# Block 2's modulations summed on VectorE during block 1's feed-forward parts, with the partitions added by one-column products

## The chip, the cores and the metric

The kernel runs on one core of one Trainium2 chip. The metric is device time in microseconds (us) of the slowest core, here the only one. Five engines with queues of their own work on it and wait for each other by semaphores: TensorE (PE; its weight loads are listed apart as PEld), VectorE (DVE), ScalarE (ACT), GpSimd (POOL) and SyncE (SP), which here does nothing but issue DMAs. "PEclk" is the granted TensorE clock as a share of full speed.

## The reference

Two blocks follow each other. Block 1 is two layers (528 tokens, width 1024) that each end in a feed-forward part; block 2 works on block 1's output `x` and a context of 256 tokens, and starts from modulations that hang on two condition vectors alone, `c_2` (for x) and `c_ctx_2` (for the context):

```python
# block 1, the end of each layer
u = rms_norm(h, ln_ffn[l])
h = h + (silu(u @ w_ffn_gate[l]) * (u @ w_ffn_up[l])) @ w_ffn_down[l]
# block 2
mod_x = silu(c) @ w_ada + b_ada          # 1024 -> 6 * 1024
mod_c = silu(c_ctx) @ w_ada + b_ada
sh1, sc1, gt1, sh2, sc2, gt2 = split(mod_x, 6);  csh1, csc1, ... = split(mod_c, 6)
hc = rms_norm(ctx, norm_pre_mix) * (1 + csc1) + csh1      # the context, first
hx = rms_norm(x, norm_pre_mix) * (1 + sc1) + sh1
...                                                       # delta rule, Fourier branch, merge
x = x + gt1 * rms_norm(yx, norm_post_mix)
x = ffn_sublayer(x, sh2, sc2, gt2, ...)                   # ends in gt2 * rms_norm(y, norm_post_ffn)
```

Of the context's modulations only the shift and scale of the mixing part are used.

## The kernel before

**One stream of weights.** All weights lie in one array, `in_stream`, in the order in which `first_tasks` (L94) and `second_tasks` (L110) name them; `plan` cuts them into pieces, most of them 128 x 1024 numbers (512 KB). `weights_sync` (L427), the program of SP, loads piece after piece into a ring of three slots, `weights`; the load of piece i first waits until piece i-3 has left its slot. Most pieces are then split in two parts for TensorE's faster format: ACT writes `weights_hi` (`split_scalar`, L500), POOL writes `weights_lo` = weights - weights_hi (`split_pool`, L513), both three pieces ahead of their use, and a slot is free when `weights_lo` is written. A few kinds (`WHOLE`, the modulations among them) are used as they are; their slot is free when TensorE has used them.

**Block 1's feed-forward part.** A layer has 11 "up" steps of four pieces each: two for the gate half, two for the up half, 128 features a piece. `features_tensor` (L539) multiplies a piece in 48 products (hi x hi, hi x lo, lo x hi) into two of the eight PSUM banks, which are given out in turn. ACT applies Silu to the gate half (`middle_work`), VectorE multiplies the up half into it (`ffn_vector`, L2145), ACT makes `middle_hi` and POOL `middle_lo`. Then the "down" product runs over 2 x 11 pieces, and VectorE adds its tiles to `h`. Layer 0 takes 528 tokens, layer 1 only the 512 that are needed.

**Between the blocks.** `modulations_tensor` (L2237) begins when layer 1's feed-forward part has ended. The 12 modulation matrices (1024 x 512 each, key `("ada", i)`, four pieces a matrix, 48 pieces in all) are streamed past the two conditions as stationary operand (2 columns); VectorE adds the bias and collects `mod` (2 x 6144) on two partitions; 32 transposes bring it to `modT`, and 4 products with `ones` spread two gate rows over the partitions (`gated`). Meanwhile `modulations_scalar` (L2265) has stored `h` to DRAM, fetched bias and post-norm gains, and applied Silu to `cond`. `modulations_vector` (L2291) ends with a `memset` of `delta_out`. Only when all of that has ended does `inputs_scalar` (L2322) load `h` again for block 2's first norms. The helpers of L202 to L238 record every instruction, so the profile names operations by them: L202 matmul, L205 transpose, L208 activation, L211 tensor_tensor, L214 tensor_scalar, L217 scalar_tensor_tensor, L223 copy, L235 memset, L238 DMA.

## Time and profile before

| what | value |
|---|---|
| median of 3 runs | 4782.89 us (4776.24 to 4792.09) |
| the profiled execution | 4803.96 us, span 4802.5 us, mean PEclk 0.864 |
| PE busy | 3996.3 us (83%) |
| PEld busy | 3264.4 us (68%) |
| VectorE busy | 1402.6 us (29%) |
| ACT busy | 1366.9 us (28%) |
| POOL busy | 1287.6 us (27%) |

The busy shares are averages over stages with different limits. The profiled execution is 21 us (0.44%) above the median of the runs. The rows for the stages at hand stand in a section below.

### The profile page before, as it was taken

What the parts mean: (1) busy time and instruction counts of PE and PEld (TensorE: products, weight loads), DVE (VectorE), ACT (ScalarE), POOL (GpSimd) and SP (SyncE); (2) the same over time, 40 slices, a digit from 0 to 9 for tenths busy, and PEclk for the clock granted to TensorE, in tenths of its full rate; (3) what the DMA queues carried; (4) which work ended last, traced back from release to release, by engine and by line L of the source; (5) the groups of instructions that cost most, each with busy time, mean ns of one, the idle gap of its engine ahead of it and who ended that gap; (6) DMA issues with size and microseconds to landing.
All of it is one profiled execution on the core that took longest, in us unless ns stands there. A gap on an engine that the chain in (4) does not pass through costs nothing. (4 is left out here: it accounts for less than half of the span.)

```text
span 4802.5 us, 53063 instructions
## 1 busy us (share of the span) xinstructions
PE 3996.3 (83%) x22050; PEld 3264.4 (68%) x22050; DVE 1402.6 (29%) x2428; ACT 1366.9 (28%) x2297; POOL 1287.6 (27%) x1170
## 2 busy tenths in 40 slices
PE   5689879778998879879769998379899979796998
PEld 4477668768986667768759971147776765575776
DVE  1343234430001143235520000323333331124541
ACT  3223332333222222332332210322432331223222
POOL 3101021144543211022245540011123220333553
PEclk9778779888998877789889999678889979998999
DMA  5011111242222211111232226201000001231322
GB/s 174 22 36 38 34 56 52 65 138 67 89 84 79 67 33 40 40 60 54 86 112 89 93 91 211 75 17 32 18 19 20 24 13 58 79 97 48 92 92 75
DMA packets 141772, 320.37 MB, mean 67 GB/s; under 512 B 47833, under 2 KB 59481, under 8 KB 141273
## 3 DMA queue, kind: packets, MB, share of 16 engines
q1 hardware_dynamic: 122160, 278.72, 18.8%
q10 hardware_dynamic: 19372, 38.25, 2.3%
q8 instruction: 175, 2.87, 0.2%
q14 instruction: 65, 0.53, 0.0%
HBM read 287.71 MB, written 33.52 MB: 67 GB/s over the span
## 5 line engine op out<-in xcount | busy, mean ns | idle before, releaser
L211 POOL TENSOR_TENSOR weights_lo<-weights,weights_hi 128x1024 fp32r<-128x1024 f32 (+1 forms) x422 | 905.6, 2147 | 2287.1 <-ACT weights_hi L208 2287.1
L202 PE MATMUL psum<-uT_hi,weights_hi 128*128 128x264 f32 (+1 forms) x2816 | 874.7, 311 | 47.2 <-issue 20.0
L202 PE MATMUL psum<-uT_hi,weights_lo 128*128 128x264 f32 (+1 forms) x2816 | 856.2, 304 | 0.0
L202 PE MATMUL psum<-uT_lo,weights_hi 128*128 128x264 f32 (+1 forms) x2816 | 850.8, 302 | 0.0
L208 ACT ACTIVATE weights_hi<-weights 128x1024 fp32r<-128x1024 f32 (+1 forms) x422 | 404.4, 959 | 1072.3 <-PE psum L202 769.1
L202 PEld LDWEIGHTS psum<-uT_hi,weights_hi 128*128 128x128 f32 x2816 | 593.2, 211 | 84.1 <-issue 53.0
L202 PEld LDWEIGHTS psum<-uT_hi,weights_lo 128*128 128x128 f32 x2816 | 593.7, 211 | 0.0
L202 PEld LDWEIGHTS psum<-uT_lo,weights_hi 128*128 128x128 f32 x2816 | 592.3, 210 | 0.0
L202 PE MATMUL psum<-hT,weights 128*128 128x512 f32 (+1 forms) x736 | 267.8, 523 | 7.0 <-DVE hT L211 6.0
L202 PE MATMUL psum<-weights_hi,middle_hi 128*128 128x512 f32 (+1 forms) x572 | 227.2, 397 | 11.2 <-POOL middle_lo L211 11.2
L202 PE MATMUL psum<-weights_hi,middle_lo 128*128 128x512 f32 (+1 forms) x572 | 226.7, 396 | 0.0
L202 PE MATMUL psum<-weights_lo,middle_hi 128*128 128x512 f32 (+1 forms) x572 | 226.3, 396 | 0.0
L202 PEld LDWEIGHTS psum<-hT,weights 128*128 128x128 f32 x736 | 140.9, 194 | 125.0 <-issue 117.4
L202 PE MATMUL psum<-weights_hi,uT_hi 128*128 128x512 f32 (+3 forms) x384 | 145.6, 379 | 67.1 <-POOL uT_lo L211 35.5
L208 ACT ACT_TABLE_LOAD x120 | 154.0, 1283 | 107.6 <-PE psum L202 61.3
L211 DVE TENSOR_TENSOR middle_work<-middle_work,psum 128x528 f32<-128x528 f32 (+1 forms) x44 | 30.6, 696 | 489.3 <-PE psum L202 489.3
L202 PE MATMUL psum<-u2T_hi,weights_hi 128*128 128x512 f32 x352 | 140.7, 400 | 14.6 <-POOL weights_lo L211 7.5
L202 PE MATMUL psum<-qkT 32*128 32x512 f32 (+8 forms) x432 | 140.4, 459 | 6.2 <-issue 2.0
L202 PE MATMUL psum<-weights_hi,uT_lo 128*128 128x512 f32 (+3 forms) x384 | 145.2, 378 | 0.0
L202 PE MATMUL psum<-weights_lo,uT_hi 128*128 128x512 f32 (+3 forms) x384 | 144.3, 376 | 0.0
L214 POOL TENSOR_SCALAR delta_r_k<-head_ktok,column 128x128 f32<-128x128 f32 x96 | 56.0, 605 | 318.3 <-PE psum L202 318.3
L202 PE MATMUL psum<-u2T_lo,weights_hi 128*128 128x512 f32 x352 | 139.1, 395 | 0.0
(420 smaller groups left out, 6801.5 us busy)
## 6 DMA issues: line engine op xcount, KB each, us to landing
weights<-in_stream SPq DMA_DIRECT2D x443, 512.0 KB, 3.6
scratch_gate<-yT SPq DMA_DIRECT2D x32, 264.0 KB, 2.2
gate<-scratch_gate SPq DMA_DIRECT2D x32, 264.0 KB, 3.5
scratch_h<-h ACTq DMA_DIRECT2D x16, 512.0 KB, 5.2
weights<-in_stream SPq DMA_DIRECT2D x64, 128.0 KB, 3.0
scratch_gate<-yT SPq DMA_DIRECT2D x32, 256.0 KB, 2.1
gate<-scratch_gate SPq DMA_DIRECT2D x32, 256.0 KB, 3.5
h<-scratch_h ACTq DMA_DIRECT2D x12, 512.0 KB, 5.0
```

Source lines behind the costliest of these rows:

```text
L202: return self.engine.matmul(*a, **k) if self.engine else SILENT
L208: return self.engine.activation(*a, **k) if self.engine else SILENT
L211: return self.engine.tensor_tensor(*a, **k) if self.engine else SILENT
L214: return self.engine.tensor_scalar(*a, **k) if self.engine else SILENT
```

## The change

The 12 modulation matrices leave block 2's part of the stream. Each is cut into four pieces of 256 x 512 (still 512 KB), 48 in all, and these are placed behind the pieces of block 1's up steps: two behind each step, four behind the last step of a layer, so that layer 0 carries matrices 0 to 5 and layer 1 matrices 6 to 11. `k.ahead(i)` replaces `i + AHEAD` in all places where ACT and POOL split ahead, and passes over the new pieces. `cond` gets its Silu in the setup, bias and post-norm gains come as small constants in columns.

`ada_vector` multiplies a piece's two 128 x 512 halves by the conditions (one number per partition) and adds them up in `ada_sums`: the first by one tensor_scalar, then seven scalar_tensor_tensor for each matrix and condition, over a ring of three sums. Matrices 0 to 3 have two conditions, the others one: 16 sums and 128 instructions, 8 in each of layer 0's steps 0 to 7, 4 in its steps 8 and 9 and in layer 1's steps 0 to 9, 8 in step 10 of either layer. They stand ahead of the step's two multiplies. A sum still has 128 partitions to be added: `ada_reduce_tensor` does that with products of one column (`ones[:, 0:1]`, moving) by 128 columns of the sum (stationary), 8 or 4 products a matrix, 64 in all, before the next step's products, and for the last matrix of each layer between "up" and "down". `ada_reduce_vector` adds the bias and writes `mod`, now 128 x 48 x 2 in columns.

What stays between the blocks: five 128 x 8 operations on VectorE, one transpose of the two gate columns to 16 rows, 16 products with a column of the identity that spread them over the partitions, the copies to `gated` and the `memset`.

```diff
-SHIFT1, SCALE1, SHIFT2, SCALE2 = range(4)
+SHIFT1, SCALE1, GATE1, SHIFT2, SCALE2, GATE2 = range(6)
+ADAS, ADA_PARTS, UPS = 12, 4, D_FF // MIX
+def ada_pieces(l, i):
+    a = l * ADAS // DEPTH + i // 2
+    parts = range(ADA_PARTS) if i == UPS - 1 else range(i % 2 * ADA_PARTS // 2, (i % 2 + 1) * ADA_PARTS // 2)
+    return [(a, q) for q in parts]
+def ada_ended(l, i):
+    return [a for a, q in ada_pieces(l, i) if q == ADA_PARTS - 1] if i >= 0 else []
 def first_tasks():
-        tasks += [(("up", l, i), D, 512) for i in range(D_FF // MIX)]
+        for i in range(UPS):
+            tasks += [(("up", l, i), D, 512)] + [(("ada", a, q), D // ADA_PARTS, 512) for a, q in ada_pieces(l, i)]
 def second_tasks():
-    tasks = [(("ada", i), D, 512) for i in range(12)]
-    tasks += [(("ab",), D, P)]
+    tasks = [(("ab",), D, P)]
...
     def used(self, i):
+        if self.pieces[i][0][0] == "ada":
+            return self.at("ada_sums", i)
...
 def setup_scalar(k):
+    ac.activation(c["cond"][:, :, :], c["cond"][:, :, :], ACT.Silu).then_inc(*k.up("cond", 0))
...
+def ada_vector(k, f, a, q):
+    ve, i = k.ve, k.index[("ada", a, q), 0]
+    w = k.raw(i).rearrange("p (k c) -> p k c", k=2)
+    ve.wait_ge(*k.at("cond", 0))
+    ve.wait_ge(*k.landed(i))
...
+    for x in range(2):
+        for who in ada_conditions(a):
+            sums, scalar = ada_sum(f, a, who), k.c["cond"][:, 2 * q + x, who:who + 1]
+            if q == 0 and x == 0:
+                ins = ve.tensor_scalar(sums, w[:, x, :], scalar, None, ALU.mult)
+            else:
+                ve.wait_ge(*k.at("ada_sums", a, q, x - 1, who) if x else k.at("ada_sums", a, q - 1, 1, who))
+                ins = ve.scalar_tensor_tensor(out=sums, in0=w[:, x, :], scalar=scalar, in1=sums, op0=ALU.mult, op1=ALU.add)
+            ins.then_inc(*k.up("ada_sums", a, q, x, who))
+def ada_reduce_tensor(k, f, a):
...
+    pe.wait_ge(*k.at("ada_sums", k.index[("ada", a, ADA_PARTS - 1), 0]))
+    for b in range(4):
+        for who in ada_conditions(a):
+            ins = pe.matmul(k.view(key, P, 2 * b + who, 2 * b + who + 1), ada_sum(f, a, who)[:, b * P:(b + 1) * P],
+                            k.c["ones"][:, 0:1], start=True, stop=True)
 def ffn_tensor(k, f):
     for i in range(D_FF // MIX):
+        for a in ada_ended(l, i - 1):
+            ada_reduce_tensor(k, f, a)
         for x in k.parts(("up", l, i)):
             features_tensor(...)
+    for a in ada_ended(l, UPS - 1):
+        ada_reduce_tensor(k, f, a)
 def ffn_vector(k, f):
     for i in range(D_FF // MIX):
+        for a in ada_ended(l, i - 1):
+            ada_reduce_vector(k, a)
+        for where in ada_pieces(l, i):
+            ada_vector(k, f, *where)
         for x in (2, 3):
...
 def modulations_tensor(k, s):
-    for i in range(12):
-        tokens_tensor(k, ("ada", i), lambda kt, first, rows: (c["cond"][:, kt, 0:2],), [(0, 0, 2)])
...
+    pe.transpose(k.view(key, 2 * KD, 0, P), c["gate_columns"][:, :], c["ident"][:, :]).then_inc(*k.filled(key))
...
+            for b in range(4):
+                at = n * KD + 4 * x + b
+                ins = pe.matmul(k.view(key, P, b * P, (b + 1) * P), c["ident"][0:2 * KD, at:at + 1].to_broadcast([2 * KD, P]),
+                                c["gate_rows"], start=True, stop=True)
 def modulations_scalar(k, s):
-    ac.dma_start(s["mod"][:, :], t["k_b_ada"])
-    ac.dma_start(s["post"][:, :], t["k_post"])
-    ac.activation(c["cond"][:, :, :], c["cond"][:, :, :], ACT.Silu)
```

VectorE at the start of layer 0's feed-forward part, before (`gained_ffn` is the end of the norm ahead of it, `middle_work` the multiply of step 0):

```order
L211 TENSOR_TENSOR gained_ffn_185<-psum,gain_ffn 128x512 [waits u_lo,filled_1]
L211 TENSOR_TENSOR gained_ffn_185<-psum,gain_ffn 128x512 [waits u_lo,filled_2]
L211 TENSOR_TENSOR gained_ffn_185<-psum,gain_ffn 128x512 [waits u_lo,filled_3]
L211 TENSOR_TENSOR middle_work_188<-middle_work_188,psum 128x528 [waits filled_0,read_4]
L211 TENSOR_TENSOR middle_work_188<-middle_work_188,psum 128x528 [waits filled_2,read_6]
```

The same place on VectorE after (line numbers are 17 higher there; `landed_2` and `landed_0` are slots of the weights' ring):

```order
L228 TENSOR_TENSOR gained_ffn_190<-psum,gain_ffn 128x512 [waits u_lo,filled_3]
L231 TENSOR_SCALAR ada_sums_194<-weights,cond 128x512 [waits landed_2]
L231 TENSOR_SCALAR ada_sums_194<-weights,cond 128x512
L234 SCALAR_TENSOR_TENSOR ada_sums_194<-weights,cond,ada_sums_194 128x512 [waits ada_sums] x2
L234 SCALAR_TENSOR_TENSOR ada_sums_194<-weights,cond,ada_sums_194 128x512 [waits ada_sums,landed_0]
L234 SCALAR_TENSOR_TENSOR ada_sums_194<-weights,cond,ada_sums_194 128x512 [waits ada_sums] x3
L228 TENSOR_TENSOR middle_work_193<-middle_work_193,psum 128x528 [waits filled_0,read_4]
L228 TENSOR_TENSOR middle_work_193<-middle_work_193,psum 128x528 [waits filled_2,read_6]
```

Eight instructions on two newly landed pieces now stand between the norm and the first multiply.

TensorE at the border between up steps 1 and 2 of layer 0, before (all products of pieces):

```order
L202 MATMUL psum<-uT_hi,weights_hi 128x264
L202 MATMUL psum<-uT_hi,weights_lo 128x264
L202 MATMUL psum<-uT_lo,weights_hi 128x264
L202 MATMUL psum<-uT_hi,weights_hi 128x264 [waits read_4,weight_lo]
L202 MATMUL psum<-uT_hi,weights_lo 128x264
L202 MATMUL psum<-uT_lo,weights_hi 128x264
```

The same border on TensorE after:

```order
L219 MATMUL psum<-uT_hi,weights_hi 128x264
L219 MATMUL psum<-uT_hi,weights_lo 128x264
L219 MATMUL psum<-uT_lo,weights_hi 128x264
L219 MATMUL psum<-ones,ada_sums_194 128x1 [waits ada_sums,read_4]
L219 MATMUL psum<-ones,ada_sums_194 128x1 x7
L219 MATMUL psum<-uT_hi,weights_hi 128x264 [waits read_6,weight_lo]
L219 MATMUL psum<-uT_hi,weights_lo 128x264
```

Eight one-column products have come in between, with a bank of their own, so that the next piece waits for the bank after.

TensorE between the blocks, before, from the last modulation piece on:

```order
L202 MATMUL psum<-weights,cond 2x512
L205 MATMUL psum<-ident,mod 128x2 [waits read_3,read_4]
L205 MATMUL psum<-ident,mod 128x2 x31
L202 MATMUL psum<-mod,ones 128x512 [waits gate_row,read_5]
L202 MATMUL psum<-mod,ones 128x512 [waits read_6]
L202 MATMUL psum<-mod,ones 128x512 [waits gate_row,read_7]
L202 MATMUL psum<-mod,ones 128x512 [waits read_0]
L205 MATMUL psum<-ident,normed_ctx 128x128 [waits normed,read_7,read_1,o_cleared,filled_0]
```

And after, from layer 1's last "down" product on (`cos` is the place that `gate_rows` lies over):

```order
L219 MATMUL psum<-weights_lo,middle_hi 128x512
L222 MATMUL psum<-ident,gate_columns 16x128 [waits gate_columns,read_7]
L219 MATMUL psum<-cos,ident 128x128 [waits read_0,read_7]
L219 MATMUL psum<-cos,ident 128x128 x3
L219 MATMUL psum<-cos,ident 128x128 [waits read_1]
L219 MATMUL psum<-cos,ident 128x128 x3
L219 MATMUL psum<-cos,ident 128x128 [waits read_2]
L219 MATMUL psum<-cos,ident 128x128 x3
L219 MATMUL psum<-cos,ident 128x128 [waits read_3]
L219 MATMUL psum<-cos,ident 128x128 x3
L222 MATMUL psum<-ident,normed_ctx 128x128 [waits normed,read_2,read_4,o_cleared,filled_3]
```

The 192 products of the modulation pieces and the 32 transposes are gone from this place; one transpose and 16 products stand there instead.

## Rows read from the trace of the kernel before

**Rows 1.** Busy time by stretch: us, each engine (instructions), PEclk, DMA share, GB/s.

```profile
1110.00:1371.00 261.00, 258.08 (x2104) 257.42 (x2103) 15.50 (x22) 70.78 (x89) 132.05 (x66) 0.99 0.28 87
2520.00:2774.00 254.00, 251.15 (x2093) 250.17 (x2092) 15.15 (x22) 70.09 (x89) 132.95 (x66) 1.00 0.29 90
2896.00:3022.00 126.00, 100.67 (x232) 18.41 (x232) 12.29 (x20) 1.41 (x3) 0.00 (x0) 0.91 0.70 217
```

**Rows 2.** Waits of layer 1's up steps: total us, times, longest us.

```profile
DVE middle_work L211 <- PE psum L202: 241.5, 22, 22.0
```

**Rows 3.** Timeline between the blocks: start us, us, engine, operation, idle before, releaser.

```profile
2894.36 0.69 DVE L211 TENSOR_TENSOR h<-h,psum 128x512 f32<-128x512 f32 x1 [0.71 <-PE psum L202]
...
2901.67 0.27 ACTq L238 DMA_DIRECT2D mod<-in_k_b_ada  x1
...
3011.92 0.24 DVE L217 SCALAR_TENSOR_TENSOR scales<-modT,gain_pre_mix 128x8 f32<-128x8 f32 x2
...
3020.71 0.69 DVE L223 COPY gated<-psum 128x512 f32<-128x512 f32 x1 [2.72 <-PE psum L202]
...
3022.20 3.47 DVE L235 MEMSET delta_out<- 128x4096 f32 x1 [0.80 <-issue]
3025.75 1.80 ACTq L238 DMA_DIRECT2D h<-scratch_h  x4
```

**Rows 4.** Timeline of TensorE: small products, two records for each call.

```profile
3320.24 0.38 PE L202 MATMUL psum<-delta_new,delta_r_k 128*128 128x128 f32 x2
3320.46 0.39 PE L202 MATMUL psum<-delta_state,delta_qh 128*128 128x128 f32 x2
```

**Rows 5.** Timeline of TensorE: two stretches of small products and their ends.

```profile
2022.96 0.60 PE L205 MATMUL psum<-ident,score_ab 128*128 128x128 f32 x4
...
2027.34 0.45 PE L202 MATMUL psum<-uT_hi,weights_hi 128*128 128x256 f32 x1
...
2062.45 0.61 PE L205 MATMUL psum<-ident,score_ab 128*128 128x128 f32 x4
...
2064.26 0.36 PE L202 MATMUL psum<-uT_hi,weights_hi 128*128 128x256 f32 x1
2064.46 0.28 PE L202 MATMUL psum<-uT_hi,weights_lo 128*128 128x256 f32 x1
```

**Rows 6.** Busy time and PEclk behind those two stretches, columns as in rows 1.

```profile
2028.00:2030.00 2.00, 2.00 (x11) 2.00 (x11) 1.25 (x2) 0.68 (x2) 0.00 (x0) 0.50 0.00 0
2064.00:2067.00 3.00, 3.00 (x27) 3.00 (x27) 0.00 (x0) 0.56 (x1) 0.00 (x0) 1.00 0.32 127
```

**Rows 7.** Timeline of ACT and its DMA queue in the setup.

```profile
11.46 0.45 ACTq L238 DMA_DIRECT2D gain_dn<-in_c_gain_dn  x1
...
44.70 1.28 ACT L208 ACT_TABLE_LOAD   x1
```

**Rows 8.** Timeline of the feed-forward parts' borders (start of layer 0's, "up" to "down").

```profile
1106.82 0.59 PE L202 MATMUL psum<-uT_hi,weights_hi 128*128 128x264 f32 x1 [3.96 <-POOL uT_lo L211]
...
2764.37 2.40 POOL L211 TENSOR_TENSOR weights_lo<-weights,weights_hi 128x1024 fp32r<-128x1024 f32 x1
...
2770.14 0.50 PE L202 MATMUL psum<-weights_hi,middle_hi 128*128 128x512 f32 x1 [2.85 <-POOL middle_lo L211]
```

**Rows 9.** Groups of VectorE by form: count, busy us, mean ns of one, idle before.

```profile
L217 DVE SCALAR_TENSOR_TENSOR head_conv_q<-head_raw_q,conv_qkv,head_conv_q 128x511 f32<-128x511 f32 x16 | 12.0, 751 | 0.6
L214 DVE TENSOR_SCALAR head_conv_q<-head_raw_q,conv_qkv 128x512 f32<-128x512 f32 x8 | 3.8, 479 | 10.2 <-ACT head_raw L208 10.2
```

**Rows 10.** Timeline of POOL and VectorE: one add beside a POOL instruction, one without.

```profile
970.17 2.41 POOL L211 TENSOR_TENSOR branch_lo<-yT,branch_hi 128x1056 fp32r<-128x1056 f32 x1 [0.17 <-ACT branch_hi L208]
970.28 2.85 DVE L211 TENSOR_TENSOR merged<-merged,part 128x528 f32<-128x528 f32 x1
...
980.12 0.71 DVE L211 TENSOR_TENSOR merged<-merged,part 128x528 f32<-128x528 f32 x1
```

**Rows 11.** DMA issues of the weights: count, KB each, us from issue to landing.

```profile
weights<-in_stream SPq DMA_DIRECT2D x443, 512.0 KB, 3.6
```

## What the change will do to the time

> **What bounds the kernel now.** I read the busy time by stretch first, for the two stages that the change touches: where modulations are to go, and where they come from. In the up steps of block 1's feed-forward parts TensorE is busy 258.08 of 261 us in layer 0 and 251.15 of 254 us in layer 1, at 0.99 and 1.00 of full clock, while VectorE works 15 us of each and POOL 132 to 133 [rows 1]. The waits say the same from VectorE's side: its 22 multiplies of layer 1 wait 241.5 us in all for TensorE's products [rows 2]. So those stages last as long as TensorE's queue does: an instruction more on TensorE lengthens them, one more on VectorE only if somebody comes to wait for it. One step is 258.08/11 = 23.5 us in layer 0 and 251.15/11 = 22.8 in layer 1, a piece 5.7 to 5.9.
>
> Between the blocks it is the other way. From 2896 to 3022 TensorE passes 192 products and little else, 16 DMA engines are busy 0.70 of the time at 217 GB/s, and POOL does nothing at all [rows 1]. No other work of the kernel lies beside that: the timeline shows the last add to `h` at 2894.36, ending at 2895.05, and block 2's load of `h` issued at 3025.75, once the `memset` has ended [rows 3]. These 130.7 us are on the path as a whole.
>
> **The change part by part.**
>
> *The stage between the blocks.* What is left after the last add to `h`: five 128 x 8 operations of VectorE at 0.24/2 = 0.12 us [rows 3], 0.6; the transpose and its copy, 0.5 by the same small rows; 16 products. A call with f32 operands and a 128-column stationary leaves two records, and two such calls start 0.22 us apart, so a record is 0.11 us (two begin at 3320.24, the next two at 3320.46) [rows 4]; I use 0.112. 32 records make 3.6 us at full clock and 7.2 at half. Then a gated copy of 0.69, the 0.80 of issue ahead of the `memset`, and its 3.47 [rows 3]. The store of `h` runs beside this: ACT goes on 6.6 us after the last add, at 2901.67 [rows 3], ahead of VectorE's end. Sum 0.6 + 0.5 + 3.6 + 0.7 + 0.8 + 3.5 = 9.7, with 0.6 for hand-overs that no row shows 10.3; at half clock 13.9. So 120.4 to 116.8 us go. TensorE comes out of layer 1's products at full clock and pauses only for the small operations, so it is nearer to the upper end, and I take **-119**. The load of weights for block 2's first pieces was hidden behind this stage and still is, since it now lies beside the "down" products.
>
> *One-column products.* 64 calls, of which those of the last matrix of each layer (4 + 4) fall between "up" and "down", where TensorE waits 2.85 us for POOL anyway [rows 8]. The other 56 calls are 112 records x 0.112 = 12.5 us, on TensorE's path. Each of their ten places also breaks a row of wide products: the first wide product after small ones starts its successor 0.20 us later where full pace has 0.12 (2064.26 to 2064.46) [rows 5], so some 0.08 on either side, 0.15 a place, 1.5 in all. Together **+14.1**. If a call with one moving column needs one record, it is 6.3 us; if the clock is at half, it is 2 x 12.5 + 1.5 = 26.5.
>
> *VectorE's sums.* By the nearest forms, a tensor_scalar of 128 x 512 is 0.479 us and a scalar_tensor_tensor 0.751 [rows 9]: 16 x 0.479 + 112 x 0.751 = 92 us, all beside TensorE. Does a step have room? At most 8 x 0.751 = 6.0, the two multiplies 2 x 0.69 = 1.4, and what POOL takes from VectorE. That last is a thing that the trace shows: an add of two SBUF operands took 2.85 us when POOL's instruction (2.41) had begun 0.11 us earlier, and 0.71 without one [rows 10]. At worst VectorE stands still for all of POOL's 132.05/11 = 12.0 us in a step. 6.0 + 1.4 + 12.0 = 19.4 of 23.5 us: it fits with 4.1 to spare, in layer 1 (mostly 4 sums a step) with more. The cost is **0**; without that cover it would be VectorE's whole 92 us.
>
> The Trainium skill ("SBUF — State Buffer", section "Who interferes with whom") says that a VectorE instruction with two SBUF inputs contends with a GpSimd one that reads SBUF, and that whichever issues first keeps the pair of ports until it has ended. The row agrees for POOL first; the other order, in which POOL is held, no row here shows, and it is the second rival.
>
> *Loads.* SP's queue now holds 24 more pieces in each feed-forward part, in a ring of three. Behind a load that waits for `ada_sums` stand the loads of later up pieces. A step of six loads, each 3.6 us to landing [rows 11], is 21.6 us even if no two overlapped, under 22.8; and the splits run three pieces, 17 us, ahead of TensorE. Tracing one step: the slot of piece 3 goes to the next step's first piece some 8 us into the step, so that lands at about 12, 11 us before TensorE needs it; the pieces behind the two modulation pieces land at about 16 and 22, needed at 28 and 34. Cost 0 in the steps. At step 10 four modulation pieces stand ahead of the "down" pieces, so the first of those lands about 12 us into the step, and POOL's last chain (a split of 2.40 us, `middle_lo`, the next split [rows 8]) slides a little: TensorE's 2.85 us become longer by 0.5 to 1 a layer. **+1.5**, at least 0, and at most 6 if all of VectorE's eight sums of a step hold POOL (8 x 0.75) ahead of one border.
>
> *Start of layer 0's part.* VectorE's first sums come in where TensorE waits 3.96 us for POOL's last `uT_lo` [rows 8]; one or two of them may hold POOL by 0.75 each. **+1**, 0 to 2.
>
> *Setup.* Two more DMA issues on ACT at 0.48 (issue to issue a little over the 0.45 of the row), a change of function table at 1.28 [rows 7], the Silu and its hand-over 0.3: **+2.6** if all is on the path, 1 if the DMAs are covered.
>
> *Sum*: -119 + 14.1 + 2.6 + 1.5 + 1 = -99.8. Against the profiled execution's own 4803.96 that is 4704. The profiled execution lies 21 us over the median of the runs, 0.44%, which I take for a difference between executions and not for one of these stages; from the median of 4782.89 the forecast is **4683**. Its own range, from the ends of the terms: the stage 1.4 better to 2.2 worse, products 8 better to 5 worse (in one or two places half clock), setup 1.6 better, borders 2.5 better to 5 worse, and 8 us either way for the run-to-run spread of the median: 4668 to 4700.
>
> **The rivals.** *The clock falls at each reduction.* A stretch of small products of 4.4 us (2022.96 to 2027.34) was followed by 0.50 of the clock, that is 1.2 GHz, in 2028 to 2030; one of 1.8 us (2062.45 to 2064.26) was followed by full clock [rows 5, 6]. Layer 0's longest reduction is 16 records, 1.8 us, the others 0.9, so the trace speaks against it, but these products have one moving column and not 64 or 128. If the clock falls, half speed for 2 to 4 us after each of ten places costs 1 to 2 us each, 10 to 20 in all: 4693 to 4703, about 4699. The Trainium skill ("TensorE: Matmul & The Clock Gate", section "HAM oscillation — how this bites in real kernels") describes a kernel that falls back to the lower clock in every turn of its loop, because the engine idles between groups of products; here the products wait for sums that were ready some 5 us before, so I don't expect those pauses.
>
> *POOL is held by VectorE* where POOL's chain is what TensorE waits for: at two borders from "up" to "down" up to 5.5 us each, which gives +11, 4694. In the steps POOL has room: 12.0 + 8 x 0.75 = 18 of 23.5 us.
>
> *The ring of three slots starves TensorE: slower than before.* With two modulation pieces of six in the ring, and freed by VectorE alone, the loads could come too late for the splits. If each of the 48 pieces puts its 3.6 us of landing [rows 11] on TensorE's path, that is 173 us against a gain of 100: 4856. It decides from 100/48 = 2.1 us a piece on. Against it: the DMA engines are busy only 0.28 and 0.29 in these stages [rows 1], and traced through, the tightest load lands 11 us early. For it: three slots are few, and VectorE may be held as above.
>
> *It brings nothing on balance*: about 2 us a piece are lost in the same way, or something hidden behind the emptied stage takes the place of its products (the store of `h`, gone after 6.6 us, can't), so the time stays at about 4783.
>
> **How the numbers follow.** The forecast has a chance of 0.74, the fallen clock 0.12, POOL held 0.06, starving 0.05, nothing on balance 0.03. The range is 4664 to 4712: it holds the forecast's own range and the second and third case, and leaves out the last two and some of the first's tails. A measurement of this kernel can tell about 0.3% (14 us) from no change. The first three cases are faster by more than that, as is a part of the small cases: faster 0.92, same 0.03, slower 0.05.
>
> **What would show it.** In the profile after: the last add to `h` and the load of `h` 9 to 14 us apart; the up steps of layers 0 and 1 longer by about 9 and 5 us (72 and 40 records), with TensorE's clock at 0.99 and no new waits of TensorE for `weights_lo`, `ada_sums` or a landing; sums of 0.48 and 0.75 us on VectorE, up to 3 where POOL is at work; VectorE's multiplies still waiting for TensorE. Records of the one-column products that are 0.22 us apart or more, or a PEclk under 0.95 in the up steps, speak for the first rival; a pause over 4 us ahead of "down" for the second; idle TensorE ahead of each second piece for the third. I am wrong if a stage that neither block shows as touched (setup, block 2's norms) is longer by more than 3 us.

## The result, and the profile after

The changed kernel takes 4670.0 us in the median of 4 runs (4668.33 to 4677.71) where the kernel before took 4779.57 in 4 runs (4774.98 to 4792.09). The ratio is 0.9754, with a 95% interval of 0.9731 to 0.9776: some 110 us by the medians, 118 by the ratio (107 to 129). The forecast was 100 us off a median of 4782.89, 4683 us in a range of 4664 to 4712. The median lies in that range; the ratio times the median of before is 4662, 2 us under its lower end. So the gain is larger than forecast, by 10 to 18 us.

The profiled execution after has 4670.68 us. Busy time by stretch: layer 0's and layer 1's up steps, and what is left between the blocks (us, each engine's busy time with its instructions, PEclk, DMA share, GB/s):

```profile
1108.00:1375.00 267.00, 264.87 (x2177) 264.78 (x2176) 99.71 (x101) 72.08 (x89) 131.80 (x66) 1.00 0.40 132
2510.00:2766.00 256.00, 253.93 (x2139) 253.37 (x2138) 78.66 (x72) 71.32 (x89) 132.75 (x66) 1.00 0.42 138
2886.00:2900.00 14.00, 7.13 (x33) 6.66 (x33) 6.01 (x10) 1.09 (x2) 0.00 (x0) 0.57 0.38 151
```

Against [rows 1], VectorE is busy 79 to 100 us in the up steps, not 15, and TensorE is as dense as before at full clock. The 126 us of streaming have become 14. The timeline between the blocks, in place of [rows 3]:

```profile
2885.81 0.69 DVE L228 TENSOR_TENSOR h<-h,psum 128x512 f32<-128x512 f32 x1 [0.71 <-PE psum L219]
...
2886.79 0.27 PE L222 MATMUL psum<-ident,gate_columns 128*16 128x128 f32 x1 [1.03 <-DVE gate_columns L228]
...
2887.43 6.87 PE L219 MATMUL psum<-cos,ident 16*128 16x128 f32 x32 [0.37 <-DVE cos L240]
...
2894.84 1.09 ACT L225 ACTIVATE gated<-psum 128x512 f32<-128x512 f32 x2 [24.59 <-DMA scratch_h<-h]
2895.83 3.47 DVE L252 MEMSET delta_out<- 128x4096 f32 x1 [0.80 <-issue]
2899.38 1.78 ACTq L255 DMA_DIRECT2D h<-scratch_h  x4
```

From the end of the last add (2886.50) to the load of `h` it is 12.9 us. The 32 records of the spreading products take 6.87 us: TensorE is at half clock there (0.57 in the stretch), so the dearer of the two prices holds, though it came out of layer 1 at full clock.

A reduction on TensorE in layer 0, and the borders from "up" to "down" and into the up steps (answering [rows 8]):

```profile
1104.02 0.59 PE L219 MATMUL psum<-uT_hi,weights_hi 128*128 128x264 f32 x1 [4.12 <-POOL uT_lo L228]
...
1153.21 0.28 PE L219 MATMUL psum<-uT_lo,weights_hi 128*128 128x264 f32 x1
1153.33 1.84 PE L219 MATMUL psum<-ones,ada_sums 128*128 128x1 f32 x16
1155.03 0.37 PE L219 MATMUL psum<-uT_hi,weights_hi 128*128 128x264 f32 x1
1155.24 0.29 PE L219 MATMUL psum<-uT_hi,weights_lo 128*128 128x264 f32 x1
...
1371.91 0.95 PE L219 MATMUL psum<-ones,ada_sums 128*128 128x1 f32 x8
1375.00 0.41 PE L219 MATMUL psum<-weights_hi,middle_hi 128*16 128x512 f32 x1 [2.13 <-POOL middle_lo L228]
```

Eight calls are 16 records and occupy 1.70 us, from 1153.33 to 1155.03, so 0.106 a record, with 0.09 more on the first wide product: 0.11 with everything. Inside the up steps no clock falls, in either profile of the changed kernel. Ahead of "down" TensorE waits 2.13 us for POOL, not 2.92, since the last reduction's 0.95 lie in the same gap. Behind that gap the clock does fall, to 0.50 for some 3 us:

```profile
1376.00:1379.00 3.00, 3.00 (x8) 2.12 (x7) 0.00 (x0) 0.00 (x0) 1.28 (x1) 0.50 0.27 30
1380.00:1383.00 3.00, 3.00 (x14) 2.42 (x14) 0.00 (x0) 0.00 (x0) 0.00 (x0) 1.00 0.07 26
```

It does so at layer 0's border in nine of ten profiles of kernels with the new stream, and in two of six with the old one, where there is no reduction; at layer 1's in seven of ten and four of six. Layer 0's "down" part lasts 154.0 to 154.6 us with that fall and 152.7 to 153.1 without, so it costs 1 to 1.5 us, which is not in the lengths of the up steps given below.

What waits in layer 0's up steps (total us, times, longest), where a starving ring would show:

```profile
DVE middle_work L228 <- PE psum L219: 124.0, 22, 16.1
DVE ada_sums L234 <- DMA weights<-in_stream: 30.8, 16, 3.4
ACT weights_hi L225 <- DMA weights<-in_stream: 19.0, 12, 4.3
PE psum L219 <- POOL middle_lo L228: 2.1, 1, 2.1
```

VectorE's multiplies still wait for TensorE, as in [rows 2]. ACT now waits for landings 12 times, at most 4.3 us, which is swallowed by the three pieces that it works ahead; TensorE waits only at the border.

To see where the rest went, the two kernels were profiled a second time. The table has the lengths of stages in us, from the starts of the same instructions in each profile (columns 1 and 2: before; 3 and 4: after).

| stage | before | before, second | after | after, second |
|---|---|---|---|---|
| start to the first scores | 148.3 | 146.9 | 148.4 | 148.7 |
| layer 0: up steps | 253.2 | 253.2 | 261.0 | 261.1 |
| layer 1: last rope statistics to last output statistics | 628.4 | 608.6 | 612.4 | 607.2 |
| layer 1: up steps | 257.3 | 257.3 | 260.8 | 261.8 |
| last add to last DMA of the load of `h` | 132.7 | 130.7 | 14.9 | 13.8 |
| block 2: last delta output to end of merge | 370.7 | 370.8 | 366.8 | 366.6 |
| block 2: last part ("down2") | 128.7 | 128.7 | 125.6 | 125.7 |

The stage between the blocks gives 117 to 118, the up steps cost 7.9 and 4.0. The 21 us by which the first profile of before lay over the median sit in layer 1's mixing, and the second profile (4771.9 us) doesn't have them. But two stages of block 2 that the change does not touch are 4.1 and 3.1 us shorter, in each pair of profiles alike.

One more stage that the change does not touch is shorter, and the table leaves it out: layer 0's mixing, from the last rope statistics to the output statistics. It lasts 702.6 to 706.9 us in the six profiles with the old stream that are reported here (704.5 in the mean) and 695.2 to 705.5 in the ten with the new one (698.7). In one stretch of it the clock falls at least twice in all six and in only two of the ten. The same instructions in the second profiles of before and after:

```profile
836.00:891.00 55.00, 54.39 (x437) 52.52 (x436) 36.35 (x88) 14.62 (x24) 7.96 (x4) 0.91 0.16 52
```

```profile
834.30:885.00 50.70, 50.09 (x438) 48.21 (x436) 35.89 (x88) 14.32 (x24) 7.78 (x4) 1.00 0.17 56
```

Why the clock falls there in the one and not in the other was not tried.

### The profile page after: what moved, and what is told of

It is laid out like the page before. It is cut to its first block and busy times, and to the rows that moved or that the text cites. A ratio compares the mean times of both kernels' runs of the same rounds, so it can differ in the third digit from the quotient of the medians.

```text
span 4669.2 us, 53085 instructions
## 1 busy us (share of the span) xinstructions
PE 3883.7 (83%) x21979; PEld 3246.5 (70%) x21979; DVE 1552.2 (33%) x2556; ACT 1368.8 (29%) x2298; POOL 1284.7 (28%) x1170
## 5 line engine op out<-in xcount | busy, mean ns | idle before, releaser
L228 DVE TENSOR_TENSOR h<-h,psum 128x512 f32<-128x512 f32 (+1 forms) x36 | 24.7, 686 | 387.0 <-PE psum L219 387.0
L234 DVE SCALAR_TENSOR_TENSOR ada_sums<-weights,cond,ada_sums 128x512 f32<-128x512 f32 x112 | 127.5, 1166 | 71.5 <-DMA weights<-in_stream 70.2
```

The costliest lines, as they stand in the source:

```text
L228: return self.engine.tensor_tensor(*a, **k) if self.engine else SILENT
L234: return self.engine.scalar_tensor_tensor(*a, **k) if self.engine else SILENT
```

## The experiments

**The changed kernel and the kernel before, once more.** No edit.

> The changed kernel once more, for a second profile. Theory 1 (the gain is the stage between the blocks, 118 us by the two profiles, less the products and the borders; what else differs between the two profiles is the clock, which falls differently from execution to execution): 4665 to 4680 us; layer 1's stretch from the first rope statistics to the last output statistics, 612 us in the first profile against 628 before, may come out anywhere from 605 to 630. Theory 2 (the reductions shift the ring of PSUM banks by three in layer 1, and that makes layer 1's mixing faster by about 10 us): the stretch is again 609 to 615.

> The kernel before, unchanged, for a second profile. Five profiles of kernels with the changed stream have layer 1's stretch from the last rope statistics to the last output statistics at 607 to 619 us; the one profile of before has it at 628. Theory 1 (the clock falls differently from execution to execution): this one lands at 605 to 622 and the whole at 4775 to 4785. Theory 2 (the ring of PSUM banks stands three banks further in layer 1 after the change, and that is worth about 15 us there): 624 to 632 again.

Measured: 4668.53 us (4660.74 to 4672.57) and 4779.6 (4769.34 to 4798.95). Layer 1's stretch is 607.2 after and 608.6 before: theory 2 falls, the 20 us of the first profile were one execution's. The row for most of that stretch in the first profile of before, and the one in the second:

```profile
1984.00:2346.00 362.00, 295.58 (x2015) 272.96 (x2014) 152.19 (x277) 107.60 (x196) 63.69 (x30) 0.84 0.15 50
```

```profile
1974.00:2325.00 351.00, 282.42 (x2017) 260.16 (x2015) 151.54 (x277) 107.10 (x196) 63.66 (x30) 0.89 0.15 51
```

The same instructions, at a clock of 0.84 and of 0.89: where TensorE is busy with small products, the clock falls differently in each execution.

**The ring of PSUM banks alone.** In the kernel before:

```diff
 def ffn_tensor(k, f):
+    if l == 0:
+        for _ in range(3):
+            k.turn("main", range(8))
     pe.wait_ge(*k.at("middle_lo", l, KF - 1))
```

> The kernel before with one thing of the change alone: behind layer 0's up steps the ring of PSUM banks is moved on by three, as the reductions move it, so that layer 1's mixing uses the banks that it uses after the change; nothing is computed differently. Theory 1: the same time as before, 4775 to 4785, the stretch 605 to 630. Theory 2: the stretch at 607 to 615 and 10 to 17 us faster, 4763 to 4770.

Measured: 4780.25 us, ratio 0.9994 (0.9982 to 1.0006), layer 1's stretch 612.5. The shifted ring is worth nothing that can be seen, and block 2's two stages stay at 370.7 and 128.8.

**The price of the one-column products**, from below and from above. One product of 8 columns in place of 4 or 8 products of one, and every product twice:

```diff
-    for b in range(4):
-        for who in ada_conditions(a):
-            ins = pe.matmul(k.view(key, P, 2 * b + who, 2 * b + who + 1), ada_sum(f, a, who)[:, b * P:(b + 1) * P],
-                            k.c["ones"][:, 0:1], start=True, stop=True)
+    ins = pe.matmul(k.view(key, P, 0, 8), ada_sum(f, a, 0)[:, 0:P], k.c["ones"][:, 0:8], start=True, stop=True)
```

> Each reduction is cut to one product of 8 columns, 2 records in place of 16 or 8 (the other modulations are left out). 92 records fewer on TensorE's path. Theory of the sum: 92 x 0.112 = 10.3 us faster than the changed kernel, about 4660. Rival 1 (the clock falls at reductions): 20 to 30 faster, 4640 to 4650.

```diff
-    for b in range(4):
+    for b in (0, 1, 2, 3) * 2:
```

> Every one-column product is made twice: 112 records more outside the gaps, 16 more in them. Theory of the sum: 12.5 us slower than the changed kernel, about 4683, the up steps of layers 0 and 1 longer by 8.1 and 4.5, the clock still 0.99 or more. Rival 1: layer 0's reductions are now 32 records, 3.6 us; if the clock falls behind them, it is 2 to 10 us more.

Measured: 4656.39 us with one product (4650.82 to 4657.76), 12 to 14 under the changed kernel; its up steps last 254.0 and 257.5 us. 62 records fewer in layer 0 are 7.0 us, 30 fewer in layer 1 are 3.3 to 4.3: 0.11 a record, as the sum had it. The first rival's 20 to 30 are excluded.

Twice as many give 4685.36 us (4678.79 to 4696.31), 15 to 17 slower. Layer 1's up steps take 265.2, 3.4 to 4.4 more, which is the price of 40 records. Layer 0's take 276.7, 15.6 more, where 72 records are 8.1. The timeline of one place and the clock behind it show the other 7.5:

```profile
1147.86 3.63 PE L219 MATMUL psum<-ones,ada_sums 128*128 128x1 f32 x32
1151.35 0.37 PE L219 MATMUL psum<-uT_hi,weights_hi 128*128 128x264 f32 x1
```

```profile
1148.00:1149.50 1.50, 1.50 (x17) 1.50 (x15) 0.70 (x1) 0.63 (x2) 0.00 (x0) 1.00 0.66 177
1149.50:1152.00 2.50, 2.50 (x22) 2.50 (x22) 0.48 (x2) 0.96 (x2) 2.41 (x2) 0.95 0.26 107
1152.00:1155.00 3.00, 3.00 (x16) 3.00 (x15) 3.00 (x4) 0.00 (x0) 1.23 (x1) 0.50 0.24 33
1155.00:1165.00 10.00, 10.00 (x83) 10.00 (x83) 2.97 (x5) 1.65 (x3) 2.41 (x1) 0.99 0.17 56
```

Behind 3.5 us of one-column products the clock is 0.50 (1.2 GHz) from about 1152 to 1155, with 16 products started where 25 would be at full clock. The rows show TensorE busy all the time. The clock falls in this way behind all four places with 32 records. So the first rival's mechanism exists; it does not act in the changed kernel's up steps, whose longest reduction is 16 records. Behind 32 records it costs 7.5/4 = 1.9 us a place, near the upper end of the 1 to 2 that the prediction gave it.

**VectorE's sums made narrow**, with all waits and loads kept:

```diff
-    ins = ve.scalar_tensor_tensor(out=sums, in0=w[:, x, :], scalar=scalar, in1=sums, op0=ALU.mult, op1=ALU.add)
+    ins = ve.scalar_tensor_tensor(out=sums[:, 0:32], in0=w[:, x, 0:32], scalar=scalar, in1=sums[:, 0:32], op0=ALU.mult, op1=ALU.add)
```

> The 112 added products on VectorE work on 32 of 512 columns (the rest of the sums is left out), so VectorE's 127 us on them shrink to about 20, with all waits and loads as they are. Theory of the sum (VectorE's sums cost nothing): 0 to 2 us faster than the changed kernel, 4668 to 4672. Rival 2 (POOL is held by VectorE where TensorE waits for it): up to 11 faster, 4659.

Measured: 4662.31 us (4650.32 to 4672.44), a median 6 to 8 lower with an interval that covers the changed kernel's; by stages, the up steps last 261.1 and 261.9 us, as in the changed kernel. VectorE's time on these products falls in layer 0 from 73.6 to 32.0 us (the expectation had it fall to a sixth), and the up steps don't move: VectorE's sums cost nothing. Their groups in layer 0, in the changed kernel (count, busy us, mean ns of one, idle before) and in this one:

```profile
L234 DVE SCALAR_TENSOR_TENSOR ada_sums<-weights,cond,ada_sums 128x512 f32<-128x512 f32 x70 | 73.6, 1096 | 31.2 <-DMA weights<-in_stream 30.8
```

```profile
L234 DVE SCALAR_TENSOR_TENSOR ada_sums<-weights,cond,ada_sums 128x32 f32<-128x32 f32 x70 | 32.0, 504 | 45.3 <-DMA weights<-in_stream 45.0
```

In the changed kernel one takes 1096 ns where the form alone is 751 [rows 9], some 24 us more in all, which I put down to POOL's 132 us of work in this stage: a fifth of the bound. The instruction that opens a sum was priced at 479 ns [rows 9] and takes far longer:

```profile
L231 DVE TENSOR_SCALAR ada_sums<-weights,cond 128x512 f32<-128x512 f32 x10 | 16.2, 1656 | 6.5 <-DMA weights<-in_stream 6.5
```

Both together leave VectorE's 100 busy us well inside the stage. POOL is hardly held in turn: its splits take 2408 ns in this stage, 2392 before.

**The sums behind the multiplies**, to bring the starving ring about:

```diff
 def ffn_vector(k, f):
-        for where in ada_pieces(l, i):
-            ada_vector(k, f, *where)
         for x in (2, 3):
...
+        for where in ada_pieces(l, i):
+            ada_vector(k, f, *where)
```

> The changed kernel with a step's sums placed behind its two multiplies on VectorE, not ahead. Their pieces then keep two of the three slots until the step's end. Traced through: the next step's second piece is loaded some 8 us later, lands at about 33 us where TensorE needs it at 28. Third rival of the prediction, brought about by this: 4 to 8 us of waiting in each of 22 steps, 90 to 170 us slower than the changed kernel, 4760 to 4840. If three slots are enough even so: 4670.

Measured, in a single run: 4861.1 us, 191 more than the changed kernel and 21 above the upper end of what was expected. The up steps last 352.6 and 333.6 us, 91.5 and 72 longer. Waits of layer 0's up steps, and on the timeline the first wait of TensorE for the sums:

```profile
ACT weights_hi L225 <- DMA weights<-in_stream: 131.7, 30, 11.3
PE psum L219 <- DVE ada_sums L234: 29.1, 5, 6.3
PE psum L219 <- POOL weights_lo L228: 19.8, 5, 4.2
```

```profile
1170.65 3.54 PE L219 MATMUL psum<-ones,ada_sums 128*128 128x1 f32 x16 [6.26 <-DVE ada_sums L234]
```

ACT's 19 us of waiting for landings have become 132. TensorE waits 49 us in ten places, and after such a wait 16 records take 3.54 us, not 1.84: half clock. At the border to "down" it waits 7.25 us for the sums and 7.70 for POOL, where the changed kernel waits 2.13. The rest of the 91, some 30 us, I put down to the lower clock (0.87 over the stage). Two effects of the order are mixed here. In 29.1 of the 49 us a reduction waits for sums that VectorE, by its program's order, now begins only when the step's products have ended; that would happen with any number of slots. Only the other 19.8, the waits for POOL's splits behind ACT's late pieces, are the starving ring of the third rival. So the ring does starve TensorE with this order, and with the sums ahead of the multiplies three slots are enough; how much of the 191 us the ring alone makes was not separated.

**Where block 2's tensors lie.** In both kernels, a gap of b bytes ahead of all of block 2's tensors:

```diff
 def second_layout(k, sp):
+    sp.take("shift", [P, b // 4])
     s["gated"] = [None, sp.take("gated_1", [P, D])]
```

> The kernel before with all of block 2's tensors 64 bytes further on in SBUF, nothing else. In the profiles of before, 87 to 88 products of 512 columns begin in 20 us of block 2's merge; in those of the changed kernel, 90, at the same clock of 1.00 and with the same waits. The one thing found that differs is where the stationary operands lie: 64 bytes off a multiple of 128 before, on one after. Address theory: the merge from the last delta output to the last copy falls from 370.7 to 366.7 us and the last part from 128.7 to 125.6, 7 us faster than before, about 4773. Rival (something else of the change, or chance): 370.7 and 128.7 again.

> The changed kernel with all of block 2's tensors 64 bytes further on, nothing else. Address theory: the two stretches go back to 370.7 and 128.7 us, 7 us slower than the changed kernel, about 4676. Rival: 366.6 and 125.6 as in the changed kernel.

> The kernel before with block 2's tensors 448 bytes further on, which is where the change puts them; nothing else. 64 bytes back in the changed kernel's favour cost it 4 + 3 us (370.5 and 128.8), but 64 bytes in the kernel before gained nothing (371.5 and 128.9), so a multiple of 128 is not the rule. Address theory: at the changed kernel's own addresses the merge takes 366.7 and the last part 125.6 us, 7 us faster than before. Rival (the addresses matter only together with something else of the change, the bank ring for one): 370.7 and 128.7.

> The kernel before with block 2's tensors 192 bytes further on. The slow cases lie at 192, 0 and 192 bytes over a multiple of 256, the fast one at 128, as weights_hi and weights_lo do; of 512 the fast one lies at 384, this one at 128. If 256 is what counts: 366.7 and 125.6, 7 us faster than before. If 512 is: 370.7 and 128.7. A shift of 64 would tell nothing more.

| kernel | stationary operands, bytes over a multiple of 256 | merge, us | last part, us |
|---|---|---|---|
| before | 192 | 370.7 | 128.7 |
| before, 64 further (4783.09 us) | 0 | 371.5 | 128.9 |
| before, 192 further (4775.54 us) | 128 | 366.9 | 125.7 |
| before, 448 further (4779.89 us) | 128 | 365.6 | 125.3 |
| after | 128 | 366.6 | 125.7 |
| after, 64 further (4675.97 us) | 192 | 370.5 | 128.8 |

The change's new constants (`mod`, `scales`, bias and gains in columns) moved everything behind them, block 2's tensors by 448 bytes and block 1's by 800; no kernel here moves block 1's alone. Block 2's shift alone makes the 7 us: the kernel before has them with nothing but the shift, the changed kernel loses them with 64 bytes. The groups of TensorE in the last part show what becomes faster (count, busy us, mean ns), in the second profile of before and in the kernel before with 448 bytes:

```profile
L202 PE MATMUL psum<-weights_hi,middle_lo 128*128 128x512 f32 x156 | 61.7, 396 | 0.0
```

```profile
L202 PE MATMUL psum<-weights_hi,middle_lo 128*128 128x512 f32 x174 | 67.7, 389 | 0.0
```

And the merge, 20 us each at full clock, in the second profiles of before and after:

```profile
4103.00:4123.00 20.00, 20.00 (x88) 16.10 (x87) 1.38 (x2) 4.16 (x5) 11.34 (x6) 1.00 0.28 81
```

```profile
3999.60:4019.60 20.00, 20.00 (x90) 16.54 (x89) 1.38 (x2) 4.37 (x6) 10.93 (x6) 1.00 0.30 89
```

Products of 512 columns start about every 0.227 us in place of 0.233 there, by their starts on the timeline, with TensorE busy throughout in both. In whole runs 7 us of 4780 stay under what these could tell (ratios 0.9994 with 448 bytes and 0.9993 with 192, intervals 0.0043 and 0.0034 wide); the stages tell it. Whether what counts is the address as such, or that it is the same offset as that of `weights_hi` and `weights_lo` (128 bytes over a multiple of 256), wasn't tried.

**The path that is left between the blocks.** The load of `h` ahead of the gated copies:

```diff
 def modulations_scalar(k, s):
     ac.wait_ge(*k.at("h_stored", "mid"))
+    for i, first, rows in tiles_of(DEPTH - 1):
+        ac.dma_start(s["h"][0:rows, i, :], t["scratch_h"][first:first + rows, :]).then_inc(*k.up("h_loaded", step=16))
 def inputs_scalar(k, s):
-    for i, first, rows in tiles_of(DEPTH - 1):
-        ac.dma_start(h[0:rows, i, :], t["scratch_h"][first:first + rows, :]).then_inc(*k.up("h_loaded", step=16))
```

> The changed kernel with the load of h issued as soon as its store has landed, ahead of the gated copies and without waiting for the spreading products and the memset. In the profile of the changed kernel the store has landed at 2894.8 and the load is issued at 2899.4, so 4 to 5 us faster than the changed kernel if only the 16 products, copies and memset are on this path: 4663 to 4666. If the load is not what comes late next (the rival), no difference.

Measured: 4654.78 us (4651.09 to 4666.93); the load's last DMA is issued 10.3 us after the last add begins, not 13.8 to 14.9. The 4 us are the edit's; the median's 14 are more than the stages show.

Then, on top of that, each tile of `h` stored behind its own last add, and the reductions of matrices 8 to 11 and the gate's spreading moved behind layer 1's end:

```diff
 def modulations_scalar(k, s):
-    for mark in residual_marks(k, "down", DEPTH - 1):
-        ac.wait_ge(*mark)
-    store_residual(k, "mid", DEPTH - 1)
+    for i, first, rows in tiles_of(l):
+        for nb in range(2):
+            ac.wait_ge(*k.emptied(("down", l, nb, "tile", i)))
+        ac.dma_start(t["scratch_h"][first:first + rows, :], k.h[0:rows, i, :]).then_inc(*k.up("h_stored", step=16))
 def modulations_tensor(k, s):
+    for a in range(8, ADAS):
+        pe.wait_ge(*k.at("ada_sums", k.index[("ada", a, ADA_PARTS - 1), 0]))
...
```

> The changed kernel with three edits: each tile of h is stored when its last add has ended, the load of h follows at once, and the reductions of the last four matrices move from layer 1's up steps into the time behind the last add, where TensorE waits some 38 us for the context's norm; the spreading of the gates moves behind them. Expected: load 4 to 5 earlier, the store another 3 to 4, 24 records on TensorE's path fewer, 2.7 and 0.15 for each of three places: 10 to 12 us faster than the changed kernel, 4657 to 4660. If VectorE's reading of the late sums holds up the norm of x: 5 faster.

> The kernel with early store and load and four late reductions once more, with more rounds: by the stages of its first profile (load of h 9 to 10 us earlier than in the changed kernel, layer 1's up steps 2 us shorter) 4657 to 4662; its first profile lost 14 us in the delta rule's stretch, which the change does not touch and which should come back to 650 to 656.

Measured: 4662.46 us the first time (4659.44 to 4682.2), 2 above what was expected, 4653.23 with five rounds (4648.08 to 4676.1), ratio to before 0.9728 (0.9702 to 0.9755). The timeline of the second:

```profile
2881.78 4.50 ACTq L255 DMA_DIRECT2D scratch_h<-h  x4
...
2884.98 4.46 PE L219 MATMUL psum<-ones,ada_sums 128*128 128x1 f32 x32
2885.18 0.69 DVE L228 TENSOR_TENSOR h<-h,psum 128x512 f32<-128x512 f32 x1 [0.70 <-PE psum L219]
...
2888.69 1.78 ACTq L255 DMA_DIRECT2D h<-scratch_h  x4
```

The load starts 2.8 us after the last add ends (12.9 in the changed kernel) and the late reductions run beside the store. Layer 1's up steps are 2 us shorter (259.1). By stages that is 11 to 12 us under the changed kernel, by the median 15 to 17, though the intervals of the two ratios overlap. The delta rule's stretch, which lost 14 us in the first profile (667.9), is 648.9 in the second: again one execution's clock.

## Why the prediction was right or wrong

| term | forecast, us | measured, us |
|---|---|---|
| stage between the blocks | -119 | -117 to -118 |
| one-column products, borders, start of layer 0's part | 14.1 + 1.5 + 1 = 16.6 | 7.9 + 4.0 = 11.9 |
| setup | +2.6 | +0.9 |
| VectorE's sums | 0 | 0 |
| loads in the steps | 0 | 0 |
| stages that the change does not touch | 0 | -7.2 |
| sum | -99.8 | some -112 |

*The stage* came out within 2 us, by another way than the likeliest: the spreading products ran at half clock, and hand-overs took less.

*The products* were right per record (0.11). What was too dear were the places around them. The 0.15 at each of ten breaks was a price from products of 128 columns [rows 5]; a reduction shows 0.106 a record within and 0.09 behind it, which the 0.112 a record already holds. And the border and the start of layer 0's part were put at +2.5. At layer 0's border the reduction fills 0.8 us of a wait that was there before, and at the start TensorE waits 4.12 us, not 3.96. Together that is 4.7 us of the miss.

*The setup*: the prediction put all of its new instructions on the path. The first scores begin at 147.4 us in the mean of six profiles with the old setup (146.4 to 148.3) and at 148.3 in the mean of ten with the new one (147.0 to 149.2): +0.9, a third of it.

*The step that failed* is the one that was never written: that a stage whose instructions, waits and clock don't change keeps its time. The new constants moved block 2's tensors, and 7.2 us went with the addresses. The prediction named "a stage that neither block shows as touched" as its test and looked for 3 us more there; it was 4 and 3 less. With that term the sum would be -107, and with all the measured terms -112: 4671 from the median it started from. That this meets the measured median so closely may be partly luck. Layer 0's mixing, 5.8 us shorter in the mean of the profiles, did not keep its time either, by its clock, and stands in no term; with it the sum would be -118, which is the gain by the ratio. Whole runs can't tell the two apart (107 to 129 by the ratio), and its cause stays open.

*The range* was narrower than its own parts. The ends that the prediction lists add up to 21.5 us better and 20.2 worse, 4662 to 4703, where it wrote 4668 to 4700; it doesn't say how it combined them. The range that it ended with, 4664 to 4712, takes in the rivals' slower times but not all of its own faster end.

*The profiled execution of before* lay 21 us over the median, and taking this for a difference between executions was right: the second profile has layer 1's mixing 20 us shorter at a higher clock. Anyone who takes the two first profiles' spans (4802.5 and 4669.2) for the gain reads 133 us.

*The rivals.* The clock at reductions: inside the up steps it does not fall behind 16 records (1.7 us) and falls behind 32 (3.5 us); at the borders it falls with and without a reduction. POOL held by VectorE: not seen; VectorE's instructions are longer beside POOL, and even making the sums narrow gains nothing in the up steps. The starving ring: shown to be one reordering away, with 19.8 us of waits for splits in layer 0's up steps, though that reordering costs more in another way (29.1 us of waiting for the sums). The Trainium skill ("TensorE: Matmul & The Clock Gate", section "HAM oscillation — how this bites in real kernels") ties the lower clock to TensorE's waiting; the kernel with the sums behind agrees (half clock after waits of 4 to 6 us), the doubled products go further, since there nothing waited.

## What to carry to other kernels

Work that hangs on no other result and keeps one stage busy with a single resource (here 24 MB through DMA) can be moved into a stage where that resource and another engine idle: price it by what it adds to the bounding engine alone, here 11.9 us against 118. Where the added instructions stand in their engine's queue decides what they cost when others wait for them, here the ring's slots and the reductions: ahead of the engine's waiting work nothing, behind it 191 us. And a change that adds a few constants moves the addresses of everything behind them: compare stages that should be equal before crediting the edit with the difference.

## What the runs showed of the hardware that was not expected

- The clock falls without any idleness: behind 32 one-column records in a row, 3.5 us, the granted clock was 0.50 for about 3 us, behind 16 (1.7 us) inside the up steps it stayed at 1.00.
- A product of 512 columns depends on where its stationary operand lies: 396 ns in the records at 192 bytes over a multiple of 256, and 389 at 128, in both kernels and both ways, 4 us of a stage of 371 and 3 of one of 129; at 0 the two stages are as long as at 192 (371.5 and 128.9).
- An f32 product of one column costs nearly what one of 128 does here, two records of 0.106 us each against 0.11 [rows 4], so 4 or 8 of them for one sum are not cheaper for having one moving column.
- In a stage of small products the same instructions can keep full clock or lose it: 50.7 us at 1.00 and 55.0 at 0.91 in layer 0's mixing, with no instruction changed.
